# Dealing gathered rows by a table, and moving silu, squares and the softmax division to ScalarE

**Trace summary.** The page is one execution under the profiler, slowest core; times in us unless marked ns, Lnnn a source line. Parts: engine busy times, 40 slices in busy tenths (PEclk is TensorE's granted clock), DMA queues, the critical chain, the costliest instruction groups (busy, mean ns, idle before and its releaser), DMA issues.

```text
span 2018.5 us, 19495 instructions
## 1 busy us (share of the span) xinstructions
PE 1620.8 (80%) x6495; PEld 836.7 (41%) x6495; DVE 1496.2 (74%) x3790; ACT 287.3 (14%) x657; POOL 1062.5 (53%) x1178
## 2 busy tenths in 40 slices
PE   7998869726996986968264999257778999999997
PEld 4573435503553333537022556023344444444443
DVE  1489785798758848848998357999999665666666
ACT  2320222102311012311011111011112000000000
POOL 0125455445664646545544245466665666566664
PEclk9998889857998997989576579578889999999999
DMA  8769898979999999989887689889989999999998
GB/s 301 286 255 397 335 343 323 352 258 333 374 393 365 400 410 372 342 310 397 299 293 276 224 310 369 283 327 389 378 331 352 396 409 410 401 400 409 409 409 322
DMA packets 202852, 703.53 MB, mean 349 GB/s; under 512 B 24672, under 2 KB 32544, under 8 KB 201728
## 3 DMA queue, kind: packets, MB, share of 16 engines
q0 software_dynamic: 168752, 621.23, 81.0%
q1 hardware_dynamic: 31600, 78.15, 10.4%
q10 hardware_dynamic: 2400, 2.92, 0.4%
HBM read 693.44 MB, written 8.77 MB: 348 GB/s over the span
## 4 chain that ended last, share of the span: by engine, by line
PE 54%; DVE 36%; DMA 6%; ACT 2%; issue 1%; SPq 0%; POOL 0%; DVEq 0%; ACTq 0%; POOLq 0%
PE F L1253 21%; DVE rows L2106 15%; PE acc L1207 6%; PE F L883 4%; PE F L1134 4%; PE F L1096 3%; DVE arena L2074 3%; PE F L1057 3%; DVE arena L2076 2%; DMA arena<-in_w_q 2%; PE F L1014 2%; DVE arena L1937 1%; DVE arena L1945 1%; PE F L1015 1%; DVE arena L1939 1%
## 5 line engine op out<-in xcount | busy, mean ns | idle before, releaser
L809 POOL DMA_INDIRECT rows<-in_u,eidx x640 | 609.0, 952 | 515.8 <-DVE dots L2106 172.1
L2106 DVE CUSTOM_DVE_ANT_0 rows<-rows,xps 128x1024 f32<-128x1024 f32 x640 | 753.5, 1215 | 117.5 <-DMA rows<-in_u,eidx 113.4
L1253 PE MATMUL F<-rows,arena 128*128 128x512 f32 x1024 | 439.6, 592 | 0.0
L819 POOL DMA_INDIRECT rows<-in_v,pair_idx x256 | 244.2, 954 | 236.9 <-DVE dots L2106 116.4
L1207 PE MATMUL acc<-rows,spread_w 128*32 128x512 f32 x1024 | 295.6, 694 | 88.5 <-DMA rows<-in_v,pair_idx 88.5
L1253 PEld LDWEIGHTS F<-rows,arena 128*128 128x128 f32 x1024 | 194.6, 190 | 244.9 <-issue 244.9
L2089 DVE SCALAR_TENSOR_TENSOR acc<-rows,dots,acc 128x1024 f32<-128x1024 f32 x127 | 163.7, 1289 | 94.8 <-DMA rows<-in_v,eidx 88.6
L826 POOL DMA_INDIRECT rows<-in_v,eidx x128 | 121.6, 950 | 66.8 <-PE F L1253 41.3
L1134 PE MATMUL F<-arena 128*128 128x128 f32 x1104 | 138.7, 285 | 22.3 <-DMA arena<-in_w_q 21.3
L883 PE MATMUL F<-arena 128*128 128x512 f32 (+1 forms) x288 | 128.1, 572 | 31.8 <-ACT arena L1398 19.4
L1134 PEld LDWEIGHTS F<-arena 128*128 128x128 f32 x1104 | 131.1, 198 | 47.5 <-DMA arena<-in_w_q 21.4
(11 more groups left out here) (308 smaller groups left out, 1589.1 us busy)
## 6 DMA issues: line engine op xcount, KB each, us to landing
rows<-in_v POOLq DMA_DIRECT2D x128, 512.0 KB, 7.3
arena<-in_w_q SPq DMA_DIRECT2D x49, 512.0 KB, 8.1
arena<-in_w_in SPq DMA_DIRECT2D x40, 512.0 KB, 7.0
rows<-in_u,eidx POOLq DMA_INDIRECT x640, 6.6
rows<-in_w_in POOLq DMA_DIRECT2D x4, 2048.0 KB, 12.5
rows<-in_w_q POOLq DMA_DIRECT2D x11, 512.0 KB, 15.7
arena<-in_w_o SPq DMA_DIRECT2D x8, 512.0 KB, 7.4
rows<-in_v,pair_idx POOLq DMA_INDIRECT x256, 6.4
```

The lines of the kernel that those rows point to most:

```text
L809: nc.gpsimd.indirect_dma_start(row_slot[place % SLOTS], None, a["u"], bass.IndirectOffsetOnAxis(eidx[:, EIDX_OF[t], pick:pick + 1], 0)).th ...
L819: nc.gpsimd.indirect_dma_start(row_slot[place % SLOTS], None, a["v"], bass.IndirectOffsetOnAxis(pair_idx[:, t, item:item + 1], 0)).then_in ...
L1253: last = mm(F[2 * j + half][:, :], dense[j][:, n, :], row_slot[place % SLOTS][:, 512 * half:512 * half + 512], start=False, stop=(n == KEY ...
L2106: v.tensor_tensor_reduce(row_slot[place % SLOTS], row_slot[place % SLOTS], xps[:, :], 1.0, 0.0, ALU.mult, ALU.add, dots[:, t, pick:pick + ...
```

**Timings so far.**

| | before |
|---|---|
| time, median of 3 (lowest to highest) | 2017.8 us (2017.63 to 2020.36) |
| profiled execution: its time; span | 2020.26 us; 2018.5 us |
| busy: PE, DVE, ACT, POOL | 1620.8, 1496.2, 287.3, 1062.5 us |
| moved by DMA | 703.53 MB, 349 GB/s over the span |
| chain that ended last | PE 54%, DVE 36%, DMA 6%, ACT 2% |

**Computes.**

```python
h = x + W_o[ret_group(n1) ; mla_group(n1)]      # n1 = RMSNorm(x); retention output is times silu(gate)
# PEER: every token picks 8 heads x 16 = 128 of 16,384 experts
u = jnp.take(u_tab, expert, axis=0)
a = jax.nn.gelu(jnp.einsum('td,thkd->thk', xb, u), approximate=False) * g
v = jnp.take(v_tab, expert, axis=0)
h = h + jnp.einsum('thk,thkd->td', a, v)
y = rms_norm(h, lnf_w)
```

**Modification.** The rows of the front part (448 u and 192 v, the same totals as before) are dealt by two tables, a count for every step of every tile, in place of shares; u and v rows are interleaved within a step. DVE's silu (from ACT's exp) becomes ACT's Silu. The squares and sums of the residual and the latents, and the multiplication of the probabilities by the inverse sum, move from DVE to ACT; the scale and epsilon of several roots go into ACT's Sqrt. The one-hot pairs of four tokens are made by two DVE operations of 128x512 in place of eight of 128x128, without the gate, which ACT multiplies in; they have two buffers of four tokens in place of six of one. In the late part u rows and quads stand closer together, row by row.

```diff
+U_ROWS = (
+    (0, 0, 0, 0, 0, 0, 0, 0, 0, 0, 0, 0, 0, 0, 0, 0, 0, 0, 0, 0, 0, 0, 0, 0, 0, 0, 0, 0, 0, 0, 0, 0, 0, 0, 0, 0, 0, 0, 0, 0, 0, 0,
+     0, 0, 0, 0, 0, 0, 0, 0, 0, 0, 0, 0, 0, 0, 0, 0, 0, 0, 0, 0, 0, 0, 0, 2, 0, 4, 0, 0, 0, 0, 2, 2, 2, 2, 2, 2, 2, 2, 2, 2, 2, 2,
...
+V_ROWS = (
+    (0, 0, 0, 0, 0, 0, 0, 0, 0, 0, 0, 0, 0, 0, 0, 0, 0, 0, 0, 0, 0, 0, 0, 0, 0, 0, 0, 0, 0, 0, 0, 0, 0, 0, 0, 0, 0, 0, 0, 0, 0, 0,
+     0, 0, 0, 0, 0, 0, 0, 0, 0, 0, 0, 0, 0, 0, 0, 0, 0, 0, 0, 0, 0, 0, 0, 0, 0, 0, 0, 0, 0, 0, 0, 0, 0, 0, 0, 0, 0, 0, 0, 0, 0, 0,
...
+def front_rows():
+
+    out, n, q = {}, 0, 0
+    for t in range(TILES):
+        for number, (u, v) in enumerate(zip(U_ROWS[t], V_ROWS[t], strict=True)):
+            made = [(k / u, "u") for k in range(u)] + [((k + 0.5) / v, "v") for k in range(v)]
+            out[t, number] = []
+            for _, kind in sorted(made):
+                out[t, number].append((kind, n if kind == "u" else q))
+                n, q = n + (kind == "u"), q + (kind == "v")
+        assert len(U_ROWS[t]) == len(steps_of(t))
+    assert (n, q) == (FRONT_U, FRONT_V)
+    return out
...
     out = [("weights", WEIGHED_LATE), ("prep", 0), ("weigh", WEIGHED_LATE)]
-    number, q = FRONT, PICKS + V1_FRONT
+    n, q = FRONT_U, FRONT_V
     for k in range(QUADS // 2):
-        out += [("unit", number), ("quad", 2 * k), ("add", q), ("unit", number + 1), ("quad", 2 * k + 1), ("add", q + 1)]
-        number, q = number + 2, q + 2
-    out += [("unit", number), ("unit", number + 1), ("prep", 1)]
-    number += 2
+        out += [("u", n), ("quad", 2 * k), ("u", n + 1), ("v", q), ("u", n + 2), ("quad", 2 * k + 1), ("u", n + 3), ("v", q + 1)]
+        n, q = n + 4, q + 2
+    out += [("u", n), ("u", n + 1), ("u", n + 2), ("prep", 1), ("u", n + 3)]
+    n += 4
     for k in range(QUADS // 2, QUADS):
-        out += [("unit", number), ("quad", 2 * k), ("add", q), ("quad", 2 * k + 1), ("add", q + 1)]
-        number, q = number + 1, q + 2
+        out += [("u", n), ("quad", 2 * k), ("v", q), ("u", n + 1), ("quad", 2 * k + 1), ("v", q + 1)]
+        n, q = n + 2, q + 2
     assert q == V_SETS
     out += [("squares", 1), ("init", 0)]
-    gathers = []
-    for n in range(number, UNITS * TILES):
-        gathers += [("unit", n), None]
+    gathers = [("u", i) for i in range(n, TILES * PICKS)]
...
                 for i in range(4):
-                    n = 4 * c + i
-                    pe.wait_ge(oh_ok, n + 1)
-                    mm(bank[:, i, :], one_hot[:, n % OH, 1, :], one_hot[:, n % OH, 0, :], start=True, stop=True
-                       ).then_inc(mm_dense, 1)
+                    pe.wait_ge(heavy_ok, 4 * c + i + 1)
+                    last = mm(bank[:, i, :], one_hot[:, c % 2, 1, i, :], one_hot[:, c % 2, 0, i, :], start=True, stop=True)
+                last.then_inc(mm_dense, 1)
...
-                    nc.scalar.activation(sgm[0], pj[:, OFF_G:OFF_G + 512], ACT.Exp, scale=-1.0).then_inc(eg_ok, 1)
+                    nc.scalar.activation(sgm[0], pj[:, OFF_G:OFF_G + 512], ACT.Silu).then_inc(eg_ok, 1)
...
+            def normalise(t, u):
+                n = t * HEADS + u
+                nk = nkeys(t)
+                act.wait_ge(sum_inv, n + 1)
+                nc.scalar.activation(prob[u % 2][:, 0:nk], prob[u % 2][:, 0:nk], ACT.Copy, scale=stat[:, 28 + u % 2:29 + u % 2]
+                                     ).then_inc(p_ok, 1)
...
+            def heavy(c):
+
+                act.wait_ge(oh_ok, c + 1)
+                for i in range(4):
+                    part, tok = one_hot[:, c % 2, 0, i, :], 4 * (c % QUADS) + i
+                    nc.scalar.activation(part, part, ACT.Copy, scale=picks_t[:, 0, tok:tok + 1]).then_inc(heavy_ok, 1)
...
+                        kv = ckvn_s if t == SAMPLE else ckv[:, t, :]
+                        for c, (at, junk) in enumerate(((OFF_CQ, cqn), (OFF_CKV, kv))):
+                            nc.scalar.activation(junk, pj[:, at:at + RANK], ACT.Square, accum_out=stat[:, 16 + c:17 + c]
+                                                 ).then_inc(ms_c, 1)
+                        act.wait_ge(ms_c, 2 * t + 2)
+                        nc.scalar.activation(stat[:, 18:20], stat[:, 16:18], ACT.Sqrt, scale=1.0 / RANK, bias=stat[:, 63:64]
+                                             ).then_inc(root_c, 1)
...
+                        act.wait_ge(h_ok, 2 * t + 2)
+                        nc.scalar.activation(h_squares, hbuf[:, :], ACT.Square, accum_out=stat[:, 30:31]).then_inc(ms_2, 1)
...
-                    dense_copy(i)
+                    heavy(i)
+                    if i % QUADS:
+                        dense_copy(i - 1)
+                    if i % QUADS == QUADS - 1:
+                        dense_copy(i)
...
             def silu(t, part):
 
                 sg, o3 = sgm[t > 0], o3_of[t > 0]
                 if part == 0:
-                    dve.wait_ge(eg_ok, t + 1)
-                    link(v.tensor_scalar(sg, sg, 1.0, None, ALU.add))
-                    link(v.reciprocal(sg, sg))
-                    link(v.tensor_tensor(sg, sg, pj[:, OFF_G:OFF_G + 512], ALU.mult))
                     return
                 dve.wait_ge(root_gn, t + 1)
                 link(v.reciprocal(stat[:, 8:16], stat[:, 8:16]))
                 link(v.tensor_tensor(o3, o3, row(stat[:, 8:16], HD), ALU.mult))
+                dve.wait_ge(eg_ok, t + 1)
                 v.tensor_tensor(mix[:, 0:512], ret_o[t > 0], sg, ALU.mult).then_inc(y_ok, 1)
-
-            def stats(t):
-
-                dve.wait_ge(y_ok if t else ev_in, t + 1)
-                kv = ckvn_s if t == SAMPLE else ckv[:, t, :]
-                v.tensor_tensor_reduce(cqn, pj[:, OFF_CQ:OFF_CQ + RANK], pj[:, OFF_CQ:OFF_CQ + RANK], 1.0, 0.0,
-                                       ALU.mult, ALU.add, stat[:, 16:17])
-                link(v.tensor_tensor_reduce(kv, pj[:, OFF_CKV:OFF_CKV + RANK], pj[:, OFF_CKV:OFF_CKV + RANK],
-                                            1.0, 0.0, ALU.mult, ALU.add, stat[:, 17:18]))
-                v.tensor_scalar(stat[:, 16:18], stat[:, 16:18], 1.0 / RANK, EPS, ALU.mult, ALU.add
-                                ).then_inc(ms_c, 1)
 
...
                 dve.wait_ge(exp_ok, n + 1)
-                link(v.reciprocal(stat[:, 28 + u % 2:29 + u % 2], stat[:, 26 + u % 2:27 + u % 2]))
-                v.tensor_scalar(prob[u % 2][:, 0:nk], prob[u % 2][:, 0:nk], stat[:, 28 + u % 2:29 + u % 2], None,
-                                ALU.mult).then_inc(p_ok, 1)
+                v.reciprocal(stat[:, 28 + u % 2:29 + u % 2], stat[:, 26 + u % 2:27 + u % 2]).then_inc(sum_inv, 1)
...
-                dve.wait_ge(h_ok, 2 * t + 2)
-                link(v.tensor_tensor_reduce(h_squares, h, h, 1.0, 0.0, ALU.mult, ALU.add, stat[:, 30:31]))
-                v.tensor_scalar(stat[:, 30:31], stat[:, 30:31], 1.0 / D_MODEL, EPS, ALU.mult, ALU.add
-                                ).then_inc(ms_2, 1)
...
-                for i in range(4):
-                    n = 4 * c + i
-                    tok = 4 * at + i
-                    if n >= OH:
-                        dve.wait_ge(mm_dense, n - OH + 1)
-                    v.tensor_scalar(one_hot[:, n % OH, 0, :], iota, picks_t[j][:, 1, tok:tok + 1],
-                                    picks_t[j][:, 0, tok:tok + 1], ALU.is_equal, ALU.mult)
-                    v.tensor_scalar(one_hot[:, n % OH, 1, :], iota, picks_t[j][:, 2, tok:tok + 1], None, ALU.is_equal
-                                    ).then_inc(oh_ok, 1)
+                if c >= 2:
+                    dve.wait_ge(mm_dense, c - 1)
+                places = iota.unsqueeze(1).to_broadcast([P, 4, KEYS])
+                for half in range(2):
+                    last = v.tensor_tensor(one_hot[:, c % 2, half], places, row(picks_t[:, 1 + half, 4 * at:4 * at + 4], KEYS),
+                                           ALU.is_equal)
+                last.then_inc(oh_ok, 1)
...
+            def row_of(n):
+                if n >= GROUP + 2 and (n - 2) % GROUP == 0:
+                    gated(n // GROUP - 1)
+                dot(n)
+
+            def run_rows(t, step):
+                for kind, n in rows_of(t, step):
+                    if kind == "u":
+                        row_of(n)
...
```

More of the change, by code:

```diff
@@ L89 @@
 WEIGHED_LATE = 7
+FINISHED_AT = {("attend", 3): "squares", ("attend", 5): "sums", ("attend", 6): "root", ("attend", 8): "scaled"}
 def ring_first(t):
@@ L121, in steps_of @@
             out.append(("weigh", g, 1))
+        if t == 3 and (step, i) in FINISHED_AT:
+            out.append((FINISHED_AT[step, i], 0, 0))
     return out
@@ L135, in stages_of @@
         beside = {0: [("rotation", 0, 0)], 1: [("rotation", 1, 0)], 2: [("rotation", 2, 0)], 3: [("rotation", 3, 0)],
[L136 to L139, removed]
+                  4: [("turn_qk", 0, 0), ("masks", 0, 0)],
+                  5: [("masks", 1, 0), ("ret_scores", 0, 0)],
+                  6: [], 7: [], 8: [("ret_sums", 0, 0)],
```

(144 more changed lines are left out.)

20 lines of the change are left out of this document (2 added, 18 removed), and 18 rows, old and new, of tables (U_ROWS, V_ROWS).

**Predicted.** Up to 1570 us VectorE and the in-order gather queue of 14 slots were taken to bound the kernel, behind it TensorE with full DMA; 2018 - 25 (pairs) - 45 (front) gave about 1948 us, 1900 to 1988 us 8 times in 10.

**Outcome.** Change in run time: -6.1%.

The changed kernel takes 1895.04 us (median of 4, 1892.38 to 1897.4) where the kernel before takes 2017.72 (median of 4, 2014.1 to 2020.36): the ratio is 0.9393, 95% interval 0.9374 to 0.9412, so about 123 us are gone.

What follows compares the result with a forecast made beforehand.

Steps and rivals of the forecast that it cites:

- The one-hot pairs: 25 us forecast: Stretches making the one-hot pairs: 76 us leave VectorE, but transfers limit the win to about 20 us; 25 us taken.
- The price of one operation: One-hot pairs: each 128x512 VectorE operation costs 692 ns, like the multiplication of that size; 128 take 89 us.
- The front: 45 us forecast: Front: silu's reciprocals, products and sums, squares and softmax division leave VectorE; with dealt rows, 45 us won.
- What fills that idle time: Between 990 and 1280 us: work leaving VectorE, with the dealt rows, can fill 52 us of idle transfer time.
- The way to the other side: Front: dealt counts misorder gathers, a filled slot blocks the queue, transfers idle 80 us more: 2028 us; slower 0.12.

**Why the prediction's direction was right and its time too long.**

The main cause of the 123 us is the dealing by the tables: in which steps the u rows (gathered rows that VectorE multiplies and sums) and the v rows (gathered rows that TensorE adds) stand. With the old counts put back and all else changed, the kernel took 1995.95 us, which is 99 us of the 123; with the dealing and the late order alone, and nearly all the rest as before, it took 1915.94 us. The one-hot pairs add 16 to 19 us. Moving silu, squares and the softmax division to ScalarE adds nothing that these runs can tell from zero: put back on VectorE (42.6 us more VectorE work) the kernel took 1895.14 us, against 1895.04. Some 5 to 8 us belong to no part that was undone by itself.

- **The one-hot pairs: 25 us forecast.** The prediction said that 76 us would leave VectorE, but that the transfers of the stretch, already at a share of 0.94 and 0.92, leave about 20 us to win. This was right in kind. VectorE lost 82 us (164.8 to 82.4), the stretch 23 (237 to 214 us), and a quad of four tokens now takes 3.84 us, in which 1.573 MB arrive, 409 GB/s. The prediction did not say that the dense stage behind it would give 5 to 6 us back. The shorter stretch fetched 381 GB/s x 214 us = 82 MB in place of 362 x 237 = 86 MB, and what it did not fetch had to come later. The size was partly luck: the 290 us counted begin at 1280 us, but the first pair at 1326. The pairs' own stretch, 237 us at a share of 0.96, had 9 us of idle transfer time; of the rest of its 23 us, about 10 are the 4 MB put off, at 409 GB/s. Over the whole kernel the pairs gave 16 to 19 us, not 25.
- **The price of one operation** was right too: 692 ns taken from a multiplication of the same size, 684 measured. The Trainium skill, "VectorE: DVE Perf Modes", section "The TRN2 errata — SBUF-src ops pay a fixed extra latency per instruction", gives (N + 151)/0.96 ns for a float32 `tensor_tensor` addition, 691 ns at N = 512; this trace agrees.
- **The front: 45 us forecast, 110 measured. This is the step that failed**, and it is a term mis-sized. The prediction took less than the idle transfer time of one stretch, 0.18 x 290 = 52 us, as what the whole front could give. The same count from the first tile's residual to the first pair gives 0.12 x 244 + 0.11 x 233 + 0.03 x 329 + 0.17 x 311 + 0.13 x 110 = 132 us. The front became 110 us shorter against it, 98 of them by the dealing (with the old counts put back, the first pair starts at 1314.2 in place of 1215.6 us). The share rose from 0.89 to 1.01 in the stretch to tile 2's residual and from 0.87 to 0.96 behind tile 4's. By the shares the idle time fell by only 76 us, from 132 to 56; the other 35 us are transfer time, since about the same bytes kept the DMA engines busy for 1095 us before and 1060 after, and why is not shown.
- **What fills that idle time** was put down to the work leaving VectorE together with the dealt rows. Work leaving VectorE was not it. With the moved work back on VectorE, the stretch to tile 2's residual (where that tile's attention and output end) took 197 us with 177.4 us of VectorE work, and without it 198 us with 168.3. What counts is where the dot products of u rows stand. The shares put 42 of tile 4's u rows behind its residual, in the expert query and the top-16 search, where VectorE was busy for 101.69 of 110 us and TensorE for 56.55. The table puts 19 there and 39 in place of 22 into attention, where VectorE waits for others. 28 us of dot products left that stretch, and it became 31 us shorter. With the u counts alone put back the kernel took 1991.13 us (92 us more, of the 99), the stretch 109 us again, and GpSimd waited 351 us in place of 224 for ring slots that VectorE had not emptied.
- **The v rows** are the other half of the same exchange: out of attention, where TensorE is on the path, into the top-16 search, which leaves TensorE idle. With the v counts alone put back the kernel took 1937.95 us, about 38 us more. With the u counts undone, the v table is worth little (1991.13 against 1995.95 us): the two are not separate gains.
- **The way to the other side**, a queue of gathers blocked by a slot that nobody empties yet, went in the other direction. That blocking was at work in the kernel before, and the dealing eased it: up to the first pair GpSimd's waits for slots held by VectorE and TensorE fell from 429 to 310 us.

The page "Perfetto Trace Analysis" of the Trainium skill, section "Optimization Strategy", says that where the most contended engine changes over time, interleaving the regimes can help. The runs here agree, and add that the way of interleaving counts: the kernel before interleaved already, and dealing the same rows to other steps was worth 99 us of 2018.

What stays open: the late order of rows and quads was not undone by itself. For the one-hot pairs, the shorter VectorE work and the other buffers (two of four tokens in place of six of one) were not separated. With the v counts put back, GpSimd's waits for slots grew by 51 us and the first pair came 46 us later, which matches the whole loss there; whether TensorE emptied them late because of the steps they stood in or because of its waits for VectorE was not separated.

**What to carry to other kernels.**

Where fill-in work of one kind per engine is spread over a list of steps, deal it step by step to the engine that waits there: VectorE's rows into TensorE's long stretches, TensorE's rows into VectorE's. Here the even shares put VectorE's rows into a stretch that VectorE limits, and 28 us of them cost 31 us there. Where all gathers go through one queue in order, a row that its engine takes late also stops the rows behind it. Before taking work off an engine, look at whether the stretch has full transfers; and size the gain of a better order by the idle time of the scarcest resource over the whole part that the order touches (132 us here, for 110 won), not over its worst stretch (52 us).

**What the runs showed of the hardware.**

One early stretch, that to tile 1's residual, took 250 us in place of 239 in the run with the old one-hot pairs, though that edit touches nothing there. The bytes moved are alike up to 300 us. TensorE's granted clock (the third number from the end) differs both ways up to there: 0.90 in place of 0.80 from 175 to 225 us, 0.73 in place of 0.81 from 225 to 300. Then the two part. The changed kernel first, then that run:

```profile
300.00:325.00 25.00, 21.55 (x139) 16.74 (x139) 22.47 (x50) 13.67 (x42) 14.02 (x15) 1.00 1.03 409
```

```profile
300.00:325.00 25.00, 24.30 (x95) 16.03 (x93) 15.23 (x47) 10.59 (x36) 7.49 (x8) 0.72 0.90 331
```

At full clock (2.4 GHz) TensorE did 139 matmuls in 21.55 busy us; with a part of the stretch at the lower level (1.2 GHz, a mean of 0.72) it did 95 in 24.30, and fewer rows were gathered (the steps in the two windows are not quite the same). Whether the clock makes the 10 us, or how this edit came to change it, was not tried. It is why the one-hot pairs are priced above by their own two stretches and not by that run's whole time alone.
